# Another order of heavy and light expert phases at the two ends of a mixture-of-experts stage

## What was changed

`work_order()` puts the first light phase directly behind the first heavy phase, and at the end two heavy phases follow each other and all light units still left come last. The gather of the first light tokens (TensorE) and their modulation (ScalarE) move ahead by one heavy unit. Loads and slots follow from the order by the functions that were there.

```diff
@@ work_order
-    order = []
-    for j in range(len(phases) + 1):
-        if j < len(phases):
-            order += [("h", n) for n in phases[j]]
-        if j > 0:
+    order = [("h", n) for n in phases[0]] + [("l", n) for n in phases[0]]
+    for j in range(1, len(phases)):
+        order += [("h", n) for n in phases[j]]
+        if 2 <= j < len(phases) - 2:
             order += [("l", n) for n in phases[j - 1]]
+    for j in range(len(phases) - 4, len(phases)):
+        order += [("l", n) for n in phases[j] if ("l", n) not in order]
     return order
@@ TensorE's loop over WORK
-                    if n == gu_units(0) - 1:
+                    if n == gu_units(0) - 2:
                         gather_first_light()
```

## What the kernel has to compute

```python
def _swiglu(h, w_gu, w_down):
    gu = h @ w_gu                      # w_gu (1024, 7168)
    f = w_gu.shape[-1] // 2
    return (jax.nn.silu(gu[..., :f]) * gu[..., f:]) @ w_down   # w_down (3584, 1024)

def _moe(h, router_w, w_gu, w_down):
    ...
    logits = (t @ router_w).astype(jnp.float32)
    top_v, top_i = lax.top_k(logits, TOP_K)
    gates = jax.nn.softmax(top_v, axis=-1)
    ...
    for e in range(N_EXPERTS):
        out = out + combine[:, e:e + 1] * _swiglu(t, w_gu[e], w_down[e])
```

## The kernel as it stood

| what | before |
|---|---|
| median of 3 runs | 1875.37 us (1875.3 to 7222.47) |
| profiled execution, its own time | 1877.2 us |
| its span in the profile | 1875.3 us |
| TensorE (PE) busy | 1798.1 us, 96% |
| VectorE (DVE) / ScalarE (ACT) busy | 1148.0 us, 61% / 898.1 us, 48% |
| chain that ended last | PE 74%, DMA 11%, DVE 9%, ACT 3% |
| loads in 1000 to 1060 us, by thirds | 244, 300, 293 GB/s |
| loads in 1300 to 1400 us | 410 GB/s |
| loads in 1840 to 1850 and 1850 to 1860 us | 365, 29 GB/s |

### Its profile

The page is one execution under the profiler, slowest core; times in us unless marked ns, Lnnn a source line. Parts: engine busy times, 40 slices in busy tenths (PEclk is TensorE's granted clock), DMA queues, the critical chain, the costliest instruction groups (busy, mean ns, idle before and its releaser), DMA issues.

```text
span 1875.3 us, 25616 instructions
## 1 busy us (share of the span) xinstructions
PE 1798.1 (96%) x10135; PEld 1319.6 (70%) x10136; DVE 1148.0 (61%) x1453; ACT 898.1 (48%) x1410; POOL 138.5 (7%) x107
## 2 busy tenths in 40 slices
PE   6989999999999999899999999999999999999997
PEld 5976788888888887677788565656665566656554
DVE  3266467756657798698867664555555655546544
ACT  3235573222246555465657454544544454535442
POOL 1000000000000114454400000000000000000000
PEclk9999999999999999999999999999999999999999
DMA  9366215665455522131268899999999999999995
GB/s 355 142 215 236 90 48 180 221 201 181 157 182 193 154 85 68 46 91 54 83 216 313 339 413 407 411 411 412 411 407 412 413 413 408 408 411 413 411 409 208
DMA packets 182458, 498.22 MB, mean 266 GB/s; under 512 B 10347, under 2 KB 62907, under 8 KB 167995
## 3 DMA queue, kind: packets, MB, share of 16 engines
q1 hardware_dynamic: 181760, 495.93, 70.1%
q10 hardware_dynamic: 571, 0.57, 0.1%
HBM read 495.42 MB, written 1.05 MB: 265 GB/s over the span
## 4 chain that ended last, share of the span: by engine, by line
PE 74%; DMA 11%; DVE 9%; ACT 3%; issue 2%; POOL 1%; ACTq 0%; SPq 0%; DVEq 0%; POOLq 0%
PE bank L998 11%; PE bank L999 11%; PE bank L1000 11%; PE bank L1688 9%; DMA raw<-in_moe_gu_w_dram 6%; PE bank L1263 4%; PE bank L1265 4%; PE bank L1264 4%; PE bank L1680 4%; DMA raw<-in_moe_down_w_dram 4%; DVE ar L3052 3%; DVE lo L2673 1%; PE bank L1363 1%; PE bank L1364 1%; PE bank L1365 1%
## 5 line engine op out<-in xcount | busy, mean ns | idle before, releaser
L2692 DVE TENSOR_TENSOR lo<-raw,hi 128x1024 fp32r<-128x1024 f32 x200 | 239.1, 1223 | 172.3 <-ACT hi L1982 168.9
L2673 DVE TENSOR_TENSOR lo<-raw,hi 128x1024 fp32r<-128x1024 f32 x172 | 213.6, 1248 | 146.2 <-ACT hi L1962 142.8
L998 PE MATMUL bank<-hi,xh_t 128*128 128x512 f32 (+1 forms) x736 | 277.2, 377 | 1.4 <-DVE xl_t L3235 1.2
L999 PE MATMUL bank<-lo,xh_t 128*128 128x512 f32 (+1 forms) x736 | 270.1, 367 | 0.0
L1000 PE MATMUL bank<-hi,xl_t 128*128 128x512 f32 (+1 forms) x736 | 270.1, 367 | 0.0
L1962 ACT ACTIVATE hi<-raw 128x1024 fp32r<-128x1024 f32 x130 | 137.2, 1061 | 260.6 <-PE bank L1265 172.6
L1982 ACT ACTIVATE hi<-raw 128x1024 fp32r<-128x1024 f32 x200 | 206.5, 1059 | 85.1 <-PE bank L1000 85.1
L2692 DVE TENSOR_TENSOR lo<-ar,hi 128x1024 fp32r<-128x1024 f32 x136 | 163.2, 1223 | 98.8 <-ACT hi L1982 96.1
L1982 ACT ACTIVATE hi<-ar 128x1024 fp32r<-128x1024 f32 x136 | 142.2, 1062 | 131.3 <-PE bank L1000 131.3
L998 PEld LDWEIGHTS bank<-hi,xh_t 128*128 128x128 f32 x736 | 139.1, 189 | 48.5 <-issue 20.6
L1688 PE MATMUL bank<-raw,ar 128*64 128x512 f32 (+1 forms) x776 | 158.4, 546 | 7.6 <-DMA raw<-in_moe_gu_w_dram 7.5
(11 more groups left out here) (388 smaller groups left out, 2791.1 us busy)
## 6 DMA issues: line engine op xcount, KB each, us to landing
raw<-in_moe_gu_w_dram SPq DMA_DIRECT2D x152, 1024.0 KB, 15.1
raw<-in_moe_down_w_dram SPq DMA_DIRECT2D x76, 1024.0 KB, 14.6
ar<-in_moe_gu_w_dram SPq DMA_DIRECT2D x72, 1024.0 KB, 15.6
ar<-in_moe_down_w_dram SPq DMA_DIRECT2D x36, 1024.0 KB, 15.2
raw<-in_ada_w_dram SPq DMA_DIRECT2D x14, 2048.0 KB, 9.4
raw<-in_ffn_gu_w_dram SPq DMA_DIRECT2D x22, 1024.0 KB, 5.2
raw<-in_ffn_down_w_dram SPq DMA_DIRECT2D x22, 1024.0 KB, 5.0
ar<-in_ada_w_dram SPq DMA_DIRECT2D x20, 1024.0 KB, 5.2
```

The source lines that it names most:

```text
L998: mm(o, a_hi, w_hi, start=first, stop=False, **kw)
L999: mm(o, a_hi, w_lo, start=False, stop=False, **kw)
L2673: TT(lo[:, p % SPL, :], raw[:, u, h * PIECE:(h + 1) * PIECE], hi[:, p % SPL, :].bitcast(F32), ALU.subtract).then_inc(done, 1)
L2692: TT(lo[:, q % SPL, :], src[:, (q % 2) * PIECE:(q % 2 + 1) * PIECE], hi[:, q % SPL, :].bitcast(F32), ALU.subtract).then_inc(m_lo, 1)
```

## Forecast, written ahead of the run

Weight loading at 407 to 413 GB/s was taken to bound the expert stage between its two ends. Gains of 0 to 2 us in front and 0 to 1 us at the end made 1875.4 less about 1.5, 1874 us, range 1867 to 1880.

## On the chip

The edit hardly moved the run time (+0.15%).

| | before | changed |
|---|---|---|
| median of 20 runs | 1876.39 us | 1878.80 us |
| ratio to the kernel before, 95% interval | 1 | 1.0015 [1.0008, 1.0022] |
| profiled execution / its span | 1877.2 / 1875.3 us | 1877.16 / 1875.3 us |
| first expert matmul to the end of the span | 870.48 us | 872.76 us |
| first expert matmul to the second light phase | 45.06 us | 48.79 us |

The change makes the kernel 0.15% slower, about 2.8 us (1.5 to 4.1 us by the interval). The two spans are alike by chance: in the profiled execution of the changed kernel the expert stage began earlier (first expert matmul at 1002.54 us, before at 1004.82 us), and what lies ahead of that matmul is not touched by the change.

The account below looks back on a forecast made before the run.

Parts of the forecast that it names:

- TensorE runs without a break there: Front of the expert stage: light gather 3.52 us, heavy phase 11 us and light phase 7.02 us follow without gaps on TensorE.
- The sum: Whole kernel: 1875.4 us less about 1.5 us, from gains of 0 to 2 us at the front and 0 to 1 us at the end.
- The swap removes no matmul, and from the third phase on the order is what it was: Front of the expert stage: 7.02 us of light matmuls only change places with the second heavy phase; later order stays.
- The load queue: Front: light slots return about 10 us earlier, second heavy phase's about 7 us later; the load at 1047.91 us unaffected; gain 0 to 2 us.
- The four light loads: Front: loads for the first four light units, issued from 1003.83 us on, should have landed when TensorE arrives at about 1020 us.
- The way to a slower time that was named: Front: early light phase waits for its four loads, 4 MiB or 10 us; not regained, 1886 us; slower by over 2%: chance 0.02.
- The last pair: End of the expert stage: two light units (3.60 us) go behind the last two heavy units, closing a short split gap, 0 to 1 us gained.

## Review

### Why the prediction was wrong

The forecast was no change within 2%, 1874 us, a little faster than before. The kernel became slower by 0.15%, 1878.8 us: inside the range, on the other side of before.

**The main cause.** The change takes the first light phase from between the second and the third heavy phase. In its 7.02 us VectorE had done two things that the third heavy phase needs, or needs out of the way: it multiplied the up sum out of the accumulator banks that the next gate phase writes (1.3 us), and it ran the router-gate block, 18 small instructions that work out the gates of the experts (4.0 us). Now TensorE waits 1.4 us for the banks and 1.5 us for low parts that VectorE makes behind the block. The second light phase, which follows the third heavy one, starts 48.79 us after the first expert matmul where it started after 45.06 us, 3.7 us late, and the load that waits for a slot of the third heavy phase goes out 3.8 us late.

Four runs show it. With the gate block alone moved to where a light phase follows, the delay of the second light phase fell from 3.7 to 1.7 us and the ratio to the kernel before from 1.0015 to 1.0000 [0.9991, 1.0009]. With half of the light phase put back between the two heavy ones it fell to 0.4 us, at a ratio of 0.9997 [0.9988, 1.0006]. With the block done twice, the old order showed no loss (1.0002 [0.9993, 1.0011]), and in the new one the ratio rose to 1.0040 [1.0027, 1.0054].

**The step that failed** was to carry "TensorE runs without a break there" over from the trace of before to the changed order. The sum had no term for work of VectorE; the front of the stage took 3.7 us longer, of which TensorE's waits for VectorE are 2.9 us. "The swap removes no matmul, and from the third phase on the order is what it was" is true of the order, but the time did not follow from it. The trace lines that the forecast rested on showed TensorE's chain only; that it was unbroken depended on VectorE's work falling beside a light phase, whose units need no split. VectorE's timeline of the kernel before has that work, the up sum from 1030.79 us and the block from 1034.26 to 1038.33 us, nearly all of it beside the light phase that runs from 1030.75 to 1037.77 us:

```profile
1030.79 1.28 DVE L3244 TENSOR_TENSOR ar<-ar,bank 128x512 f32<-128x512 f32 x2 [0.40 <-PE bank L1000]
...
1034.26 0.17 DVE L3328 TENSOR_SCALAR ar<-con 128x8 f32<-128x8 f32 x1
...
1038.17 0.16 DVE L3344 CAST cnt<-ar 128x8 int32<-128x8 f32 x1
```

The Trainium skill, Perfetto Trace Analysis, section "Matmuls", says that independent groups of matmuls should rotate through different banks so that one's evacuation overlaps the next's matmuls. The trace agrees from the other side: gate and up sums share their banks here, and once the light phase is gone TensorE stands 1.4 us until VectorE has emptied them.

**The load queue.** Forecast was a gain of 0 to 2 us from slots that come free earlier, and that the first down load, the one behind the next twelve loads, waits for a heavy unit that keeps its place. The first half held for a while only: loading first fell back (216 against 361 GB/s in the second ten microseconds), but 40 us into this stretch 0.36 MB more had been loaded, 0.9 us. The second was wrong: the load kept its place in the order, but its slot is freed by VectorE's split of a third-phase unit, and with that phase its issue slipped from 44.08 to 47.87 us after the first of these loads. For ten microseconds loading fell to 53 GB/s (182 before), and 70 us into the stretch it was 3.7 us behind. From there on both kernels load at about 410 GB/s, as forecast, so the delay is not made good: the last light gate unit, which waits for its load, starts 3.1 us late, and from the first expert matmul to the end of the span 2.28 us of it are left in the profiled executions. In the other runs too the delay at the front is there at that unit: 1.7 us became 1.9 with the block moved, 0.4 us became -0.3 with half of the light phase put back, and 8.4 us became 7.8 with the block done twice in the new order.

**The four light loads.** As forecast they land in time: TensorE waits for none of them ahead of the first light phase. The way to a slower time that was named (that phase waiting for its loads, 10 us) did not happen; a slower time came another way.

**The last pair.** Forecast 0 to 1 us gained. From the last light gate unit to the last addition the trace shows 48.51 us before and 48.08 us changed, 0.4 us won, too little for the timed runs to resolve. With the last pair alone put back it was 48.51 us again, so this step was right.

### What to carry to other kernels

When phases trade places, list for every engine what it did beside the phase that goes, not only what the phase did itself: here TensorE was unbroken because VectorE's work fell into its easy stretches. The same block of 18 small instructions (4 us) cost nothing that could be measured where a light phase followed, and some 2 us of delay where a heavy one did; moving the block by one phase took that part away without another order of the matmuls. Where loads run at their full rate behind a start-up stretch, as here from 70 us on, a slot freed late in that stretch is not made good later: 3.1 of the 3.7 us were still there at the last light gate unit.

### What was not expected of the hardware

With the arithmetic of the router-gate block done twice in the new order, TensorE stood for 5.0 us, from 1043.04 to 1048.06 us. Towards the end of that wait its granted clock fell to half (1.2 GHz), and it stayed there for some 3 us. The windows of 1 us (granted clock third from the right):

```profile
1046.00:1047.00 1.00, 0.00 (x0) 0.00 (x0) 0.90 (x6) 0.00 (x0) 0.00 (x0) 1.00 0.00 0
1047.00:1048.00 1.00, 0.00 (x0) 0.00 (x0) 1.00 (x2) 0.00 (x0) 0.00 (x0) 0.80 0.00 0
1048.00:1049.00 1.00, 0.94 (x2) 0.83 (x3) 1.00 (x2) 0.00 (x0) 0.00 (x0) 0.50 0.00 0
1049.00:1050.00 1.00, 1.00 (x4) 0.73 (x3) 1.00 (x5) 0.00 (x0) 0.00 (x0) 0.50 0.00 0
1050.00:1051.00 1.00, 1.00 (x4) 0.81 (x3) 1.00 (x3) 0.00 (x0) 0.00 (x0) 0.50 0.00 0
1051.00:1052.00 1.00, 1.00 (x5) 0.83 (x5) 1.00 (x2) 0.00 (x0) 0.00 (x0) 1.00 0.00 0
```

The matmuls of that stretch start 0.43 us apart (1049.08, 1049.51), afterwards 0.23 (1051.59, 1051.82). From 1048.06 to 1050.79 us six of them took 2.73 us where 1.38 us would do, 1.35 us more. The second light phase came 8.35 us later than before in this run, 0.8 us more than the 3.73 us of the changed kernel and the 3.85 us of the second pass add up to; the half clock is enough for that, though no run takes it apart. The Trainium skill, TensorE: Matmul & The Clock Gate, Part 1, gives 1.2 GHz as the clock of an idle array and 2.4 GHz as that of a busy one. The rows agree: the clock fell while TensorE stood and rose while it worked. In the changed kernel itself the waits of 1.4 and 1.2 us left the granted clock at 1.00 in every one of the first seven stretches of 10 us, so the clock has no part in what is lost there.
